# Attention weights transposed by DMA, and z shifted by way of DRAM, in an encoder layer

**Profiler page.** The page is one execution under the profiler, slowest core; times in us unless marked ns, Lnnn a source line. Parts: engine busy times, 40 slices in busy tenths (PEclk is TensorE's granted clock), DMA queues, the critical chain, the costliest instruction groups (busy, mean ns, idle before and its releaser), DMA issues.

```text
span 1373.7 us, 28181 instructions; the slowest of 8 cores (1362.9 to 1373.7 us)
## 1 busy us (share of the span) xinstructions
PE 1299.5 (95%) x10000; PEld 739.2 (54%) x10000; DVE 591.3 (43%) x1610; ACT 532.9 (39%) x1430; POOL 322.0 (23%) x435
## 2 busy tenths in 40 slices
PE   1799999999999999999999999999999989999997
PEld 1465555555664565565445655555655456666443
DVE  0355666476226422223473466655822632222125
ACT  1545667454115511113262376654621541111012
POOL 1103444210335200001221244432023510000121
PEclk9999999999999999999999999999999999999999
DMA  9916554578651433764527354547333153344223
GB/s 169 226 37 135 108 101 90 100 200 155 115 102 32 80 74 62 154 143 107 134 108 153 76 119 94 107 98 220 63 62 63 32 111 74 62 75 95 51 55 126
DMA packets 36262, 143.11 MB, mean 104 GB/s; under 512 B 7385, under 2 KB 9433, under 8 KB 26389
## 3 DMA queue, kind: packets, MB, share of 16 engines
q0 software_dynamic: 12432, 83.65, 34.3%
q1 hardware_dynamic: 23693, 57.67, 14.7%
HBM read 193.56 MB, written 11.40 MB: 149 GB/s over the span
## 4 chain that ended last, share of the span: by engine, by line
PE 85%; DMA 5%; ACT 3%; DVE 3%; issue 2%; POOL 1%; SPq 1%; POOLq 0%; DVEq 0%; ACTq 0%
PE psum_all L747 24%; PE psum_all L692 17%; PE psum_all L765 11%; PE psum_all L610 10%; PE psum_all L477 5%; DMA wsl<-wg 5%; PE psum_all L629 5%; PE psum_all L559 3%; PE psum_all L716 2%; PE psum_all L545 2%; PE psum_all L576 2%; DVE hT L1153 1%; ACT arena L805 1%; POOL arena L1650 1%; PE psum_all L484 1%
## 5 line engine op out<-in xcount | busy, mean ns | idle before, releaser
L747 PE MATMUL psum_all<-hT,wsl 128*128 128x384 bf16 x2112 | 345.3, 326 | 7.3 <-DMA wsl<-wg 3.2
L747 PEld LDWEIGHTS psum_all<-hT,wsl 128*128 128x128 bf16 x2112 | 205.8, 98 | 145.2 <-issue 10.3
L1478 DVE TENSOR_TENSOR arena<-psum_all,arena 128x384 bf16<-128x384 f32 x132 | 73.4, 557 | 261.9 <-PE psum_all L747 250.8
L765 PE MATMUL psum_all<-wsl,arena 128*128 128x512 bf16 x792 | 172.9, 379 | 0.0
L1035 ACT ACTIVATE arena<-psum_all 128x384 bf16<-128x384 f32 x132 | 64.8, 492 | 263.8 <-PE psum_all L747 260.7
L1598 POOL TENSOR_TENSOR arena<-arena 128x384 bf16<-128x384 f32 (+2 forms) x152 | 125.4, 846 | 150.4 <-DVE arena L1267 150.4
L894 ACT ACTIVATE arena<-arena 128x193 f32<-128x193 f32 x288 | 127.7, 445 | 80.6 <-DVE arena L1260 80.4
L298 POOL DMA_DIRECT2D wsl<-wg x68 | 37.5, 551 | 500.6 <-PE psum_all L747 241.8
L610 PE MATMUL psum_all<-hT,wsl 128*128 128x416 bf16 (+2 forms) x768 | 146.1, 336 | 0.0
L692 PE MATMUL psum_all<-hT,wsl 128*128 128x384 bf16 x768 | 141.3, 327 | 3.9 <-DMA wsl<-wg 1.7
L692 PE MATMUL psum_all<-arena,wsl 128*128 128x384 bf16 x768 | 141.4, 327 | 0.0
(11 more groups left out here) (119 smaller groups left out, 1364.1 us busy)
## 6 DMA issues: line engine op xcount, KB each, us to landing
wsl<-wg POOLq DMA_DIRECT2D x68, 1024.0 KB, 10.3
arena<-xp SPq DMA_DIRECT2D x34, 512.0 KB, 11.0
wsl<-wd POOLq DMA_DIRECT2D x8, 1408.0 KB, 9.9
yp<-arena SPq DMA_DIRECT2D x16, 512.0 KB, 2.7
arena<-arena SPq DMA_DIRECT2D x64, 78.2 KB, 2.4
arena<-arena SPq DMA_DIRECT2D x64, 78.2 KB, 2.2
arena<-arena SPq DMA_DIRECT2D x64, 78.1 KB, 2.8
arena<-arena SPq DMA_DIRECT2D x64, 78.1 KB, 2.2
```

The costliest lines, as they stand in the source:

```text
L747: m = nc.tensor.matmul(ps[:, 0:384], lhsT=v[:, kc, c0:c0 + 128], rhs=self.hT[:, kc, n0:n1], start=(kc == 0), stop=(kc == 7))
L765: m = nc.tensor.matmul(bank[t][:, :], lhsT=self.actT[:, 11 * kh + kc, 128 * t:128 * t + 128], rhs=v[:, kc, :], start=(kh == 0 and kc == 0) ...
L1478: i = nc.vector.tensor_tensor(out=self.actT[:, 2 * gi + fc, n0:n1], in0=self.bank(key)[:, 0:384], in1=self.sgs[turn % 2], op=ALU.mult)
```

**Timings so far.**

| what | value |
|---|---|
| time, median of 3 runs (lowest to highest) | 1449.79 us (1375.69 to 1598.78) |
| profiled execution: its own time | 1375.19 us |
| its span on the slowest of 8 cores | 1373.7 us (the cores: 1362.9 to 1373.7) |
| TensorE matmuls busy | 1299.5 us (95%) |
| VectorE, ScalarE, GpSimd busy | 591.3 (43%), 532.9 (39%), 322.0 us (23%) |
| granted clock of TensorE | 0.993 of full speed |
| hardware DMA queue | 23693 packets, 57.67 MB, 14.7% of 16 engines' span |
| software DMA queue | 12432 packets, 83.65 MB, 34.3% |
| chain that ended last | PE 85%, DMA 5%, ACT 3%, DVE 3% |

**Task.**

```python
# A: attention over the own chunk of 64 frames and the 128 frames before it
p = jnp.exp(s - m)
p = p / (jnp.sum(p, axis=-1, keepdims=True) + jnp.exp(sk - m))
o = jnp.einsum('bnkgqj,bnjkd->bnqkgd', p.astype(vb.dtype), vb)
# B: conv module
z = a * jax.nn.sigmoid(g)
zp = jnp.concatenate([prev.astype(z.dtype), z], axis=1)
y = lax.conv_general_dilated(zp, dw_w[:, None, :].astype(z.dtype), (1,), 'VALID',
                             dimension_numbers=('NWC', 'WIO', 'NWC'),
                             feature_group_count=D_CONV) + dw_b
# joined, then a residual, a SwiGLU feed-forward and a last norm
m = (sigmoid(g_a) * A @ w_attn_out + sigmoid(g_b) * B) @ w_out
```

**Patch.** The eight transposing matmuls of a step and the copy out of PSUM go. In their place SyncE issues one transposing DMA from pn to one of three tiles (two before); the values follow four steps after the scores (three before). A chunk of z is written to DRAM in one transfer and read back in four, one for each shift. SyncE's program for the stage goes by the steps now, so that both kinds of transfers take turns.

```diff
+LAG = 4
...
+        self.z_d = nc.dram_tensor("z_rows", [2, 128, ZW], BF16, kind="Internal").ap()
...
-        self.PTs = [cut(47152 + 2048 * i, [2, 4, 128], BF16) for i in range(2)]
+        self.PTs = [cut(b, [8, 128], BF16) for b in (47168, 49216, 108640)]
...
-        halves = 2 * (len(self.attention_steps()) + 3)
+        halves = 2 * (len(self.attention_steps()) + LAG)
...
-        def transposes(n):
-            pe.wait_ge(self.sig("pool_attn"), ("pn", s, n))
-            ps = self.claim(2, ("pt", s, n), self.sig("dve_attn")).bitcast(BF16)
-            pn = self.pnb[n % 3]
-            for half in range(2):
-                for k in range(4):
-                    c0 = 128 * (4 * half + k)
-                    m = nc.tensor.transpose(out=ps[:, c0:c0 + 128], in_=pn[:, k, 128 * half:128 * half + 128], identity=self.identb[:, :])
-            m.then_inc(done.sem, done.count(("pt", s, n)))
...
-            pe.wait_ge(self.sig("dve_attn"), ("pt", s, n))
+            pe.wait_ge(self.sig(f"pt_landed{n % 3}"), (s, n))
...
-            pts = self.PTs[n % 2]
+            pts = self.PTs[n % 3].rearrange("p (k half) q -> p half k q", half=2)
...
-            if n >= 3:
-                values(n - 3)
-            if 2 <= n < ns + 2:
-                transposes(n - 2)
+            if n >= LAG:
+                values(n - LAG)
...
-        def evacuate(n):
-            dve.wait_ge(self.sig("pe_attn"), ("pt", s, n))
-            self.dve_copy(self.PTs[n % 2].rearrange("p f k q -> p (f k q)"), self.bank(("pt", s, n)).bitcast(BF16), done, ("pt", s, n))
...
                 if n >= 3:
-                    pool.wait_ge(self.sig("pe_attn"), ("pt", s, n - 3))
+                    pool.wait_ge(self.sig(f"pt_landed{n % 3}"), (s, n - 3))
...
-    def sp_conv(self, s):
+    def sp_attention_and_conv(self, s):
 
         sp = self.sp
         sp.wait_ge(self.sig("pool_attn"), ("zeros", s))
+        pieces = self.pieces_between(s)
+        ns = len(self.attention_steps())
+        at = {piece: h // 2 for h, half in enumerate(pieces) for piece in half}
+        ready = [max(at["a", c, 2], at["y", c - 2, 2] if c >= 2 else 0) for c in range(8)]
+        for n in range(ns + LAG + 1):
+            for c in range(8):
+                if ready[c] == n - 2:
+                    self.sp_shifts(s, c)
+            if 1 <= n <= ns:
+                self.sp_transpose(s, n - 1)
+            for c in range(8):
+                if ready[c] == n - 1:
+                    self.sp_chunk(s, c)
...
-            for k in range(4):
-                for g in range(4):
-                    self.fetch(self.zs[c % 2][32 * k:32 * k + 32, g, 96:ZW - k], self.zc[c % 3][32 * g:32 * g + 32, 96 + k:ZW], f"zs_landed{c % 2}",
-                               (s, c) if k == 3 and g == 3 else (s, c, k, g))
...
+    def sp_transpose(self, s, n):
+
+        sp = self.sp
+        d = self.sig(f"pt_landed{n % 3}")
+        sp.wait_ge(self.sig("pool_attn"), ("pn", s, n))
+        if n >= 3:
+            sp.wait_ge(self.sig("pe_attn"), ("o", s, n - 3))
+        i = self.nc.sync.dma_start_transpose(out=self.PTs[n % 3], in_=self.pnb[n % 3].rearrange("p k j -> p (k j)"))
+        i.then_inc(d.sem, d.count((s, n), 16))
+
+    def sp_chunk(self, s, c):
...
+        if c >= 2:
+            sp.wait_ge(self.sig(f"zs_landed{c % 2}"), (s, c - 2))
+        elif s == 1:
+            sp.wait_ge(self.sig(f"zs_landed{c % 2}"), (0, c + 6))
+        self.fetch(self.z_d[c % 2, :, 96:ZW], self.zc[c % 3][:, 96:ZW], f"z_landed{c % 2}", (s, c))
+
+    def sp_shifts(self, s, c):
+
+        sp = self.sp
+        sp.wait_ge(self.sig(f"z_landed{c % 2}"), (s, c))
+        if c >= 2:
+            sp.wait_ge(self.sig("pe_conv"), ("y", s, c - 2, 2))
+        for k in range(4):
+            self.fetch(self.zs[c % 2][32 * k:32 * k + 32, :, 96:ZW - k], self.z_d[c % 2].rearrange("(g p) w -> p g w", g=4)[:, :, 96 + k:ZW],
+                       f"zs_landed{c % 2}", (s, c) if k == 3 else (s, c, k))
```

More of the change, by code:

```diff
@@ L231, in allocate @@
         self.pnb = [cut(41008 + 2048 * i, [4, 256], BF16) for i in range(3)]
-        self.PTs = [cut(47152 + 2048 * i, [2, 4, 128], BF16) for i in range(2)]
-        self.smst = cut(51248, [3, 12], F32)
+        self.PTs = [cut(b, [8, 128], BF16) for b in (47168, 49216, 108640)]
+        self.smst = cut(51264, [3, 12], F32)
         self.zc = [cut(51408 + 2 * ZW * i, [ZW], BF16) for i in range(3)]
@@ L241, in allocate @@
         self.uT = cut(92264, [8, NQ], BF16)
-        self.tokst = [cut(104552 + 1024 * i, [256], F32) for i in range(4)]
+        self.tokst = [cut(104544 + 1024 * i, [256], F32) for i in range(4)]
         self.ccb = cut(110696, [2, D], BF16)
@@ L587, in pe_attention_and_conv @@
         pe.wait_ge(self.sig("d_Vc"), (s, 1))
-        for n in range(ns + 3):
+        for n in range(ns + LAG):
             if n < ns:
@@ L905, in act_attention_and_conv @@
         self.act_turn = 0
-        for n in range(ns + 3):
+        for n in range(ns + LAG):
             if n < ns:
                 exponent(n)
-            if n >= 3:
-                output(n - 3)
+            if n >= LAG:
+                output(n - LAG)
             for half in range(2):
@@ L1268, in inverse @@
             r.then_inc(done.sem, done.count(("inv", s, n)))
-        def evacuate(n):
-            dve.wait_ge(self.sig("pe_attn"), ("pt", s, n))
-            self.dve_copy(self.PTs[n % 2].rearrange("p f k q -> p (f k q)"), self.bank(("pt", s, n)).bitcast(BF16), done, ("pt", s, n))
         self.dve_turn = 0
-        for n in range(ns + 3):
+        for n in range(ns + LAG):
             if n < ns:
                 minimum(n)
-            if 2 <= n < ns + 2:
-                evacuate(n - 2)
-            if n < ns:
                 inverse(n)
@@ L1310, in dve_piece @@
             if i == 0 and c >= 3:
-                dve.wait_ge(self.sig(f"zs_landed{(c - 3) % 2}"), (s, c - 3))
+                dve.wait_ge(self.sig(f"z_landed{(c - 3) % 2}"), (s, c - 3))
             dve.wait_ge(self.sig("act_glu"), ("g", s, c, i))
@@ L1580, in pool_attention_and_conv @@
         used = []
-        for n in range(len(steps) + 3):
+        for n in range(len(steps) + LAG):
             halves = pieces[2 * n:2 * n + 2]
@@ L1614, in pool_cache_columns @@
         if c >= 3:
-            pool.wait_ge(self.sig(f"zs_landed{(c - 3) % 2}"), (s, c - 3))
+            pool.wait_ge(self.sig(f"z_landed{(c - 3) % 2}"), (s, c - 3))
         cols = self.zc[c % 3][:, 1154:1346].rearrange("p (b q) -> p b q", b=2)[:, :, 0:30]
@@ L1675, in sync_program @@
             self.sp_tokens(s)
-            self.sp_conv(s)
+            self.sp_attention_and_conv(s)
             self.sp_residual(s)
@@ L1751, in sp_tokens @@
             self.store(self.nvs[:, 0:64, :], self.cv[:, 64:128, :], "d_cache", 1)
-    def sp_conv(self, s):
+    def sp_attention_and_conv(self, s):
         sp = self.sp
         sp.wait_ge(self.sig("pool_attn"), ("zeros", s))
-        for c in range(8):
[L1758 to L1763, removed]
-            for k in range(4):
-                for g in range(4):
-                    self.fetch(self.zs[c % 2][32 * k:32 * k + 32, g, 96:ZW - k], self.zc[c % 3][32 * g:32 * g + 32, 96 + k:ZW], f"zs_landed{c % 2}",
-                               (s, c) if k == 3 and g == 3 else (s, c, k, g))
+        pieces = self.pieces_between(s)
[11 more added lines that the diff above has]
+                    self.sp_chunk(s, c)
+        for c in range(8):
+            if ready[c] >= ns + LAG - 1:
+                self.sp_shifts(s, c)
+        self.sp_cache_rows(s)
@@ new lines, in sp_transpose @@
+    def sp_transpose(self, s, n):
[8 more added lines that the diff above has]
+        sp = self.sp
+        sp.wait_ge(self.sig("pool_cc"), (s, c))
+        sp.wait_ge(self.sig("dve_glu"), ("a", s, c, 2))
+        if s == 0:
+            sp.wait_ge(self.sig("dve_glu"), ("halo", s, c))
+        if c >= 2:
[3 more added lines that the diff above has]
+        self.fetch(self.z_d[c % 2, :, 96:ZW], self.zc[c % 3][:, 96:ZW], f"z_landed{c % 2}", (s, c))
@@ new lines, in sp_shifts, with sp_cache_rows @@
+    def sp_shifts(self, s, c):
+        sp = self.sp
+        sp.wait_ge(self.sig(f"z_landed{c % 2}"), (s, c))
[4 more added lines that the diff above has]
+                       f"zs_landed{c % 2}", (s, c) if k == 3 else (s, c, k))
+    def sp_cache_rows(self, s):
+        sp = self.sp
```

**Estimate beforehand.** It took TensorE to bound the kernel in the attention stage: 44.7 + 12.7 = 57.4 us at best, less about 12 us for late weights and longer lag, so 45 us off 1375.19 us: 1330 us, range 1305 to 1440 us.

**After the run.** The kernel now needs 4.2% more time.

The changed kernel is slower: the ratio to the kernel before is 1.0417, with a 95% interval of 1.0402 to 1.0432. Its median is 1433.68 us (1431.11 to 1528.76, 4 runs), that of before, with one run more, 1413.08 us; one run of the changed kernel and two of before were disturbed, so the ratio goes by the others, 1431.11, 1434.99 and 1432.38 us against 1375.69 and 1376.37 us. It is some 57 us more on 1376. The profiled execution took 1431.11 us, its span is 1429.6 us.

What follows compares the result with a forecast made beforehand.

Steps and rivals of the forecast that it cites:

- its rival: SyncE's queue: a transpose costs 5.4 us of issue, a step 6.1 instead of 4.06 us, ending at 1525 us; slower 0.30.
- I take it that it fits on most steps: SyncE's queue in the attention stage: a transpose fits the 2.5 us left per step after 0.75 us of z issues.
- 44.7 + 12.7 = 57.4 us at best: TensorE, attention stage: most that removing the transposing matmuls and the short gaps before them could save.
- The 12.7 us of gaps: TensorE, attention stage: short gaps in front of the transposing blocks, 64 of them, most to go with the matmuls.
- The 44.7 us: TensorE, attention stage: time of the 576 transposing matmuls that the change takes off, counted as saved in full.

Runs made afterwards that it cites:

- the kernel with two chunks and small weights: Changed kernel with only two chunks of z per pass through DRAM and six attention-stage weight loads cut to 256 of 4096 columns; 1373.25 us, ratio 0.9969 to the kernel before.

**Why the prediction was wrong.**

It forecast 1330 us, 45 us faster; the kernel came out 57 us slower (a ratio of 1.0417 on 1376 us). Its range, 1305 to 1440 us, took this in, with a chance of 0.30 for slower; that chance stood on its rival, judged last below, and not on what happened.

**The main cause.** The transposed weights reach TensorE too late, because SyncE does z's transfers and the transposes in one order and stands still in between. After the store of a chunk of z it waits until the store is in DRAM (54.0 us over 16 chunks) before it issues the reads, and no transpose is issued meanwhile. TensorE, which had no such wait before, waited 71.6 us for transposed weights. With the reads alone moved behind two transposes SyncE's wait fell to 12.1 us and the ratio to the kernel before from 1.0417 to 1.0132: 39 of the 57 us. With transposes that cost next to nothing (three per pass, all else as changed) the ratio is 0.9899, so that the transposing transfers, as the change arranges them, cost 71 us in all. No run issued z and the transposes from different queues.

**"I take it that it fits on most steps": the step that failed.** The prediction gave SyncE 3.3 us for a step, took off 0.75 us for the issues of z's transfers, and left 2.5 us for the issue of a transpose. This issue took 1.27 us at the median, but 22 of 72 took over 3 us, all behind earlier transfers of SyncE's that had not landed, and the mean of 2.5 us used up all that was allowed. The 54.0 us of waits for the stores, 0.75 us per step, came on top and stood in no term. And the sum was a mean over all steps, while TensorE waits for the late ones. Where SyncE is held, by a wait or by plain issues, transposes are late: with z's 16 old transfers per chunk, which take SyncE 11.56 us in a row, the ratio was 1.0530 without any trip to DRAM.

**The DMA engines, a term that was left out.** The prediction read SyncE's queue and not the engines behind it. A transpose is 1056 packets. Against the kernel with three transposes per pass, six in all, the hardware queue's packets took 24.8% of 1429.6 us instead of 17.4% of 1361.6 us, 117.6 us for 66 transposes, so 1.8 us of all 16 engines each. (The Trainium skill, in "DMA: Bandwidth & Descriptors", section "Latency and other measured facts", gives an effective 261 GB/s for a DMA transpose with a non-contiguous middle dimension; 256 KB would take 1.0 us by that, an estimate, and the 1.8 us measured here are longer.) They share the engines with the weights: a transpose that lands in 3.0 us at best took 11.49 us beside a load of 1 MB, in a stretch of 16 us in which the weights took 48.5% of the engines' time and the transposes 46.3%. (The Trainium skill, in "DMA: Bandwidth & Descriptors", section "Rules for kernel authors", says that transfers issued from different engines all run on the same 16 DMA engines and interleave; the trace of that stretch agrees, by the two shares just named.) With most of z left out the ratio was 1.0091; with the attention stages' weight loads cut to a sixteenth as well, 0.9969. That is worth 17 us.

**"44.7 + 12.7 = 57.4 us at best": mis-sized too.** The matmuls did go, but not so much time with them. With transposes that cost next to nothing the kernel gained 14 us, not 57. Another 18 us are the order of VectorE's work: the copy out of PSUM, which the prediction called off the path and worth nothing, had stood ahead of the inverse, and without it VectorE stands there for ScalarE's exponents (111.8 us in 72 steps, against 31.9 us in 44 before) and gets late to the next scores. With the inverse one step later the ratio went from 0.9899 to 0.9770, and the two attention stages, one in each pass, took 269.3 us, 34 us less than before, with TensorE busy for nearly all of it. So the rest of the 57 us was hardly there to be won. The 12.7 us of gaps were read wrongly: they belong to the loads of the transposes' weights, which run beside other matmuls, as the waits of the kernel before show.

```profile
PEld psum_all L559 <- issue: 12.7, 64, 0.2
```

TensorE's row for line 559 in the earlier trace rows has 0.0 us of idle time before it, and TensorE was idle for 1.3 us of the two stages in all. The 44.7 us were too much as well. TensorE's busy time in the stages fell by 36.8 us (302.1 to 265.3), since a part of the transposes' time ran together with the ends of their neighbours: by the trace of before only 31.2 of the 44.7 us are time in which nothing but transposes ran. The way of z through DRAM, which alone gave a ratio of 1.0073, lengthened the two stages by 2.4 us only.

**The way to the other side,** the prediction's rival, had the right engine, SyncE setting the pace, with a wrong price: a transpose was to cost 5.4 us of issue and the kernel to end at 1525 us. The issue cost 2.5 us on the mean; with the waits and the shared engines the loss was still less than half as large.

**What to carry to other kernels.**

A queue that serves a tight cadence must not wait for the round trip of another transfer: put enough other work between a transfer and what waits for it in the same queue, and count the longest stretch without an issue against what the buffers cover, not the mean. A cheap issue does not make a transfer cheap: here the transposes took the DMA engines as much time as a load of weights of the same size. Before a saving is added up from a profile, check whose idle time a row shows: a gap of the weight loads is no gap of the matmuls. Before work is taken off a saturated engine, look how much slack the next chain has: with the first limit gone the step here was set by VectorE waiting for ScalarE, and moving one small instruction (18 us) was worth more than the removal itself had given (14 us).

**What the runs showed of the hardware.**

- A transpose of 128 x 1024 bf16 from SBUF to SBUF: 1.23 us of issue on SyncE and 3.0 us to landing at best, 1056 packets, about 1.8 us of all 16 DMA engines.
- The issue of a transpose is not constant. In the changed kernel the ten issues made when all of SyncE's earlier transfers had landed took 1.23 to 1.28 us; all 22 that took over 3 us, at most 9.35 us, were made with some still under way. Others took 1.23 us with as many under way, so what decides is not shown. In the kernel with two chunks and small weights the longest was 5.21 us.
- 1.05 MB in 4224 packets of transposes took 46.3% of the engines' time in a stretch, 1.05 MB in 144 packets of weights 48.5%: the count of packets alone did not tell the price.
- After 5.90 us of idle TensorE needed 2.96 us, at a granted clock of 0.50, for eight matmuls that took 1.58 us in the kernel before; the mean granted clock of the two stages fell from 0.99 to 0.93 and 0.88. Such a wait costs more than its own length.
